# Merge phase: heads of the weight blocks moved from GpSimd to ScalarE, modulation columns moved to the loading queue

### What does this kernel compute?

```python
def adaln(cvec, w_mod, b_mod):
    return jnp.split(jax.nn.silu(cvec) @ w_mod + b_mod, 6, axis=-1)
...
def merge_branches(o, z, rows, cols, hgrn_norm_g, w_a, w_pool, pool_scale, w_b, w_out):
    bn, length = z.shape[:2]
    o_gated = rms_norm(o, hgrn_norm_g).reshape(bn, length, HGRN_WIDTH).astype(z.dtype) * jax.nn.silu(z[..., OG_OFF:P_OFF])
    y_a = o_gated @ w_a
    y_b = pool_branch(z[..., P_OFF:GA_OFF], rows, cols, w_pool, pool_scale) @ w_b
    y = jax.nn.sigmoid(z[..., GA_OFF:GB_OFF]) * y_a + jax.nn.sigmoid(z[..., GB_OFF:IN_COLS]) * y_b
    return y @ w_out
...
    sh1x, sc1x, g1x, sh2x, sc2x, g2x = adaln(c[:, None, :], w_mod, b_mod)
    ...
    new_hx = hx + g1x * merge_branches(ox, zx, rows, GRID_W, hgrn_norm_g, w_a, w_pool, pool_scale, w_b, w_out)
    vx = modulate(rms_norm(new_hx, norm2_g), sh2x, sc2x)
    new_hx = new_hx + g2x * expert_choice_moe(vx, w_router, w_e_gate, w_e_up, w_e_down)
```

### What was edited?

ScalarE makes the heads of the weight blocks, by an activation with Copy, and waits there for the load, for TensorE and for the tail of the block before; GpSimd makes the tails only. The head of block 0's branch A comes after the four `yb` heads in ScalarE's list. The load of a weight block waits for both its tails of two blocks before. The modulation columns are issued by SyncE, those of block 0 before the first output weights and the others between the weights of the next block and the gates; ScalarE's queue no longer carries them. The `zero` tile goes, and the semaphore `pool_set` is folded into `s_bias`.

```diff
--- before.py
+++ after.py
@@ -1233,7 +1233,6 @@
         w_head = sb("w_head", [P, KA, P], F32R)
         w_tail = sb("w_tail", [P, KA, P], F32R)
         gate = sb("gate", [P, 2, T])
-        zero = sb("zero", [P, 1])
         ones = sb("ones", [P, P])
         weighed = sb("weighed", [P, 2, D])
         landing = [stage[:, i, :] for i in range(STAGE)] + [spare[:]]
@@ -1245,12 +1244,12 @@
         s_gate = [sem(f"gate_landed{i}") for i in range(2)]
         act_in = sem("act_in_head")
         v_in = sem("v_in_tail")
-        pool_set = sem("pool_set")
         s_first = sem("first_b_landed")
         s_mod = [sem(f"mod_landed{i}") for i in range(2)]
-        s_bias = sem("bias_landed")
+        s_bias = sem("rows_cleared_bias_landed")
         pe_sum = sem("pe_modulation_summed")
-        pool_w = Steps(ctx, nc, "m_pool_w", ["head_b", "tail_b", "head_a", "tail_a"])
+        act_w = Steps(ctx, nc, "m_act_w", ["b", "a"])
+        pool_w = Steps(ctx, nc, "m_pool_w", ["b", "a"])
         pe_m = Steps(ctx, nc, "m_pe", ["b", "a"])
         v_m = Steps(ctx, nc, "m_v", ["gb", "ga", "sum"], lead=2)
         v_mod = Steps(ctx, nc, "m_v_mod", [f"{part}{k}" for part in "cr" for k in range(KT)])
@@ -1271,7 +1270,7 @@
                 at = m * P if isinstance(m, int) else sp.snap(m * P)
                 lo, hi, w = (0, KT, w_a) if part == "a" else (KT, KA, w_b)
                 if not (isinstance(m, int) and m < 2):
-                    sp.wait_ge(pool_w.sem, pool_w.after(m - 2, "head_a" if part == "b" else "tail_a"))
+                    sp.wait_ge(pool_w.sem, pool_w.after(m - 2, part))
                 landed = s_first if isinstance(m, int) and m == 0 and part == "b" else s_w[slot]
                 sp.dma_start(w_raw[:, slot, lo:hi, :], w[:, :, bass.ds(at, P)]).then_inc(landed, 16)
 
@@ -1285,6 +1284,13 @@
                     sp.wait_ge(v_m.sem, v_m.after(m - 1, "sum"))
                     src = dram["gates"].rearrange("g d t -> (g d t)")[bass.ds(at, P * T)].rearrange("(p t) -> p t", t=T)
                     sp.dma_start(gate[:, g, :], src).then_inc(s_gate[g], 16)
+
+            def load_modulation(j, i):
+
+                for slot, group, part in ((0, 3 + i, "c"), (1, 2 + 3 * i, "r")):
+                    at = group * D + j * MC if isinstance(j, int) else sp.snap(group * D + j * MC)
+                    sp.wait_ge(v_mod.sem, v_mod.after(2 * j + i - 1, f"{part}{KT - 1}"))
+                    sp.dma_start(w_mod[slot], mod_columns[:, :, bass.ds(at, MC)]).then_inc(s_mod[slot], 16)
 
             def load_input(i):
                 if i >= STAGES:
@@ -1301,11 +1307,12 @@
                 load_input(i)
                 if i == STAGES:
                     load_block(1, 1)
-            sp.wait_ge(pool_set, 3)
+            sp.wait_ge(s_bias, 2)
             sp.dma_start(gates[0:1, 0, :], dram["b_mod"][0:1, 2 * D:3 * D]).then_inc(s_bias, 16)
             sp.dma_start(gates[0:1, 1, :], dram["b_mod"][0:1, 5 * D:6 * D]).then_inc(s_bias, 16)
             load_gates(0)
             sp.wait_ge(v_in, KA)
+            load_modulation(0, 0)
             for k in range(HELD):
                 sp.dma_start(landing[4 + k], w_out[:, k, :]).then_inc(s_in[4 + k], 16)
             sp.dma_start(router[:], dram["w_router"].rearrange("a (k p) e -> p (a k) e", p=P)).then_inc(s_in[4], 16)
@@ -1314,6 +1321,7 @@
 
                 if not last:
                     load_block(2 * j + i + 1, 1 - i)
+                load_modulation(j, i)
                 load_gates(2 * j + i)
 
             ahead(0, 1)
@@ -1326,29 +1334,18 @@
         @block.gpsimd
         def _(pool):
             pool.sem_inc(pool_w.sem, pool_w.credit)
-            pool.memset(zero[:], 0.0).then_inc(pool_set, 1)
-            pool.memset(ones[:], 1.0).then_inc(pool_set, 1)
-            pool.memset(gates[:], 0.0).then_inc(pool_set, 1)
-            pool.wait_ge(pool_set, 1)
-
-            def split_block(m, i, landed):
+            pool.memset(ones[:], 1.0).then_inc(s_bias, 1)
+            pool.memset(gates[:], 0.0).then_inc(s_bias, 1)
+
+            def split_tail(m, i):
                 for part, lo, hi in PARTS:
-                    if isinstance(m, int) and m == 0 and part == "b":
-                        pool.wait_ge(s_first, 16)
-                    else:
-                        pool.wait_ge(s_w[i], landed)
-                    pool.wait_ge(pe_m.sem, pe_m.after(m - 1, part))
-                    pool.tensor_tensor(w_head[:, lo:hi], w_raw[:, i, lo:hi], zero[:].unsqueeze(2).broadcast_to([P, hi - lo, P]),
-                                       ALU.add).then_inc(pool_w.sem, 1)
-                    pool.wait_ge(pool_w.sem, pool_w.after(m, "head_" + part))
+                    pool.wait_ge(act_w.sem, act_w.after(m, part))
                     pool.tensor_tensor(w_tail[:, lo:hi], w_raw[:, i, lo:hi], w_head[:, lo:hi].bitcast(F32),
                                        ALU.subtract).then_inc(pool_w.sem, 1)
 
-            split_block(0, 0, 16)
-            split_block(1, 1, 32)
-            with pool.Fori(1, KT // 2) as j:
+            with pool.Fori(0, KT // 2) as j:
                 for i in range(2):
-                    split_block(2 * j + i, i, 32 * j + 16 * (i + 1))
+                    split_tail(2 * j + i, i)
 
         @block.tensor
         def _(pe):
@@ -1356,7 +1353,7 @@
 
             def branch(m, slot, part, first):
                 lo, hi, ps = (0, KT, ps_a) if part == "a" else (KT, KA, ps_b)
-                pe.wait_ge(pool_w.sem, pool_w.after(m, "tail_" + part))
+                pe.wait_ge(pool_w.sem, pool_w.after(m, part))
                 if not first:
                     pe.wait_ge(v_m.sem, v_m.after(m - 2, "sum"))
                 for k in range(lo, hi):
@@ -1376,7 +1373,7 @@
                 for i in range(2):
                     for part in "ba":
                         branch(2 * j + i, i, part, False)
-            pe.wait_ge(pool_set, 3)
+            pe.wait_ge(s_bias, 2)
             pe.wait_ge(v_mod.sem, v_mod.after(KT - 1, f"r{KT - 1}"))
             pe.wait_ge(v_m.sem, v_m.after(KT - 2, "sum"))
             for g, ps in enumerate((ps_a[0], ps_b[0])):
@@ -1391,20 +1388,27 @@
 
         @block.scalar
         def _(act):
+            act.sem_inc(act_w.sem, act_w.credit)
+
+            def split_head(m, slot, parts=PARTS):
+                for part, lo, hi in parts:
+                    if m == 0 and part == "b":
+                        act.wait_ge(s_first, 16)
+                    else:
+                        act.wait_ge(s_w[slot], 32 * (m // 2) + 16 * (slot + 1))
+                    act.wait_ge(pe_m.sem, pe_m.after(m - 1, part))
+                    act.wait_ge(pool_w.sem, pool_w.after(m - 1, part))
+                    act.activation(w_head[:, lo:hi], w_raw[:, slot, lo:hi], ACT.Copy).then_inc(act_w.sem, 1)
+
+            split_head(0, 0, PARTS[:1])
             for i, k in enumerate(ORDER):
+                if i == KA - KT:
+                    split_head(0, 0, PARTS[1:])
                 act.wait_ge(s_in[i % STAGES], 16 * (i // STAGES + 1))
                 act.activation(in_head[:, k, :], landing[i % STAGES], ACT.Copy).then_inc(act_in, 1)
 
-            def load_modulation(j, i):
-
-                for slot, group, part in ((0, 3 + i, "c"), (1, 2 + 3 * i, "r")):
-                    at = group * D + j * MC
-                    act.wait_ge(v_mod.sem, v_mod.after(2 * j + i - 1, f"{part}{KT - 1}"))
-                    act.dma_start(w_mod[slot], mod_columns[:, :, bass.ds(at, MC)]).then_inc(s_mod[slot], 16)
-
-            act.wait_ge(v_in, KA)
-            for m in range(KT):
-                load_modulation(m // 2, m % 2)
+            for m in range(1, KT):
+                split_head(m, m % 2)
             act.wait_ge(v_mod.sem, v_mod.after(KT - 1, f"r{KT - 1}"))
             for k in range(HELD, STAGE + 1):
                 act.dma_start(landing[k - HELD], w_out[:, k, :]).then_inc(s_in[k - HELD], 16)
@@ -1436,7 +1440,7 @@
             for i, k in enumerate(ORDER):
                 v.wait_ge(act_in, i + 1)
                 v.tensor_tensor(in_tail[:, k, :], landing[i % STAGES], in_head[:, k, :].bitcast(F32), ALU.subtract).then_inc(v_in, 1)
-            v.wait_ge(s_bias, 32)
+            v.wait_ge(s_bias, 2 + 32)
 
             def gated(m, i):
                 v.wait_ge(pe_m.sem, pe_m.after(m, "b"))
```

### What did one profiled run look like?

How to read it: one execution, slowest core, us unless ns; L and a number is a source line. 1 busy time by engine, 2 the same in 40 slices (tenths; PEclk the granted TensorE clock), 3 DMA queues, 4 the chain that set the end, 5 groups by cost and what they waited for, 6 DMA issues and landing times. The chain is left out here.

```text
span 1980.3 us, 30531 instructions
## 1 busy us (share of the span) xinstructions
PE 1778.1 (90%) x11747; PEld 1471.0 (74%) x11747; DVE 1316.8 (66%) x1413; ACT 757.0 (38%) x917; POOL 658.1 (33%) x390
## 2 busy tenths in 40 slices
PE   5999999999999999999969979934899999999992
PEld 3788777878788887878757768823788787887872
DVE  5770036465564747474637984584899999999984
ACT  5110112223231323223230005441777777777662
POOL 2353432434251515335324310023043332433423
PEclk8999999999999999999989999966999999999996
DMA  9222310101010101011148753252999999999995
GB/s 319 92 96 95 106 42 23 44 23 50 26 42 21 48 16 48 23 41 48 44 168 278 229 203 116 96 199 75 381 376 381 391 373 392 388 377 391 374 343 191
DMA packets 173007, 345.02 MB, mean 174 GB/s; under 512 B 9143, under 2 KB 99996, under 8 KB 172830
## 3 DMA queue, kind: packets, MB, share of 16 engines
q1 hardware_dynamic: 143780, 285.52, 39.3%
q10 hardware_dynamic: 24570, 42.06, 5.9%
q0 software_dynamic: 4608, 16.78, 3.3%
HBM read 308.68 MB, written 35.65 MB: 174 GB/s over the span
## 5 line engine op out<-in xcount | busy, mean ns | idle before, releaser
L2160 DVE TENSOR_TENSOR e_w_tail<-e_w_raw,e_w_head 128x2048 fp32r<-128x2048 f32 x122 | 272.4, 2282 | 8.3 <-ACT e_w_head L2067 8.3
L2067 ACT ACTIVATE e_w_head<-e_w_raw 128x2048 fp32r<-128x2048 f32 x128 | 236.3, 1904 | 16.1 <-DMA e_w_raw<-in_w_e_gate 8.9
L86 PE MATMUL h_ps_z<-ux_head,h_w_head 128*128 128x512 f32 (+1 forms) x560 | 209.5, 374 | 0.0
L88 PE MATMUL h_ps_z<-ux_head,h_w_tail 128*128 128x512 f32 (+1 forms) x560 | 204.8, 366 | 0.0
L87 PE MATMUL h_ps_z<-ux_tail,h_w_head 128*128 128x512 f32 (+1 forms) x560 | 204.6, 365 | 0.0
L1974 POOL TENSOR_TENSOR e_settled<-e_zero_u 128x1 uint32<-128x1 uint32 x16 | 124.1, 7756 | 233.5 <-DVE e_rows L2199 233.5
L86 PE MATMUL h_ps_z<-ux_head,first_head 128*128 128x512 f32 (+1 forms) x352 | 135.3, 384 | 19.4 <-POOL h_w_tail L765 14.5
L2165 DVE TENSOR_TENSOR e_w_tail<-e_w_raw,e_w_head 128x2048 fp32r<-128x2048 f32 x64 | 143.5, 2284 | 8.1 <-ACT e_w_head L2073 8.1
L763 POOL TENSOR_TENSOR h_w_head<-h_w_raw,h_zeros 128x512 fp32r<-128x512 f32 x54 | 58.6, 1085 | 238.7 <-PE h_ps_z L88 235.3
L88 PE MATMUL h_ps_z<-ux_head,first_tail 128*128 128x512 f32 (+1 forms) x352 | 131.2, 373 | 0.0
L87 PE MATMUL h_ps_z<-ux_tail,first_head 128*128 128x512 f32 (+1 forms) x352 | 131.0, 372 | 0.0
(11 more groups left out here) (307 smaller groups left out, 4348.9 us busy)
## 6 DMA issues: line engine op xcount, KB each, us to landing
e_w_raw<-in_w_e_gate SPq DMA_DIRECT2D x64, 1024.0 KB, 9.9
e_w_raw<-in_w_e_up SPq DMA_DIRECT2D x64, 1024.0 KB, 7.3
e_w_raw<-in_w_e_down SPq DMA_DIRECT2D x64, 1024.0 KB, 7.1
stage<-in_w_mod ACTq DMA_DIRECT2D x16, 1024.0 KB, 5.4
h_w_raw<-in_w_in SPq DMA_DIRECT2D x54, 256.0 KB, 2.9
first_raw<-in_w_in SPq DMA_DIRECT2D x36, 256.0 KB, 2.9
wmod<-in_w_mod SPq DMA_DIRECT2D x8, 1024.0 KB, 10.2
m_gate<-scr_gates SPq DMA_DIRECT2D x16, 512.0 KB, 4.4
```

The costliest lines, as they stand in the source:

```text
L86: pe.matmul(out, w[0], x[0], start=start, stop=False)
L88: return pe.matmul(out, w[1], x[0], start=False, stop=stop)
L2067: act.activation(w_head[:, n % SPLIT], w_raw[:, n % RAW], ACT.Copy).then_inc(act_gu.sem, 1)
L2160: v.tensor_tensor(w_tail[:, n % SPLIT], w_raw[:, n % RAW], w_head[:, n % SPLIT].bitcast(F32), ALU.subtract).then_inc(v_gu.sem, 1)
```

### How long did it take before?

| | us |
|---|---|
| median of 3 runs | 1983.57 (1982.84 to 1985.09) |
| the profiled execution: own time, span | 1982.09, 1980.3 |
| merge phase: first load issued, first weight matmul begins | 1018.9, 1025.3 |
| last weight matmul begins; first matmul of the closing sum | 1168.3; 1175.3 |
| next phase: first load issued | 1185.35 |
| TensorE's granted clock, share of full: 1025 to 1037, 1054 to 1156, 1173 to 1185 | 0.78, 1.00, 0.72 |
| 1105 to 1122: busy TensorE, VectorE, GpSimd, ScalarE | 16.74, 16.36, 6.86, 0.00 of 17.00 |
| median landing of 1 MB of modulation columns / 0.5 MB of `w_a` | 5.4 / 8.9 |

### Did it help?

New time over old: 0.9936, so faster.

| | before | after |
|---|---|---|
| median, us | 1984.33 (4 runs, 1982.84 to 1985.15) | 1972.07 (4 runs, 1970.04 to 1975.56) |
| ratio, 95% interval | | 0.9936 (0.9918 to 0.9954) |
| profiled execution: own time, span | 1982.09, 1980.3 | 1971.57, 1969.8 |
| merge phase, from its first load to the first load of the next phase | 166.46 | 151.93 |

The kernel is 12.3 us faster by the medians, 1968.5 had been predicted. In the two traces the merge phase alone is 14.5 us shorter.

The account below looks back on a forecast made before the run. VectorE, held up by GpSimd, bounds the merge stage, then TensorE would; weight matmuls ending 6 us earlier, a 6.68 us wait gone and a closing sum 2 us shorter make 15 us: 1968.5 us, 8 in 10 between 1964.5 and 1974.5.

Parts of the forecast that it names:

- the way from the loaded weights to their tails: Merge phase, weight blocks: the experiments' rival claim that this shortened way made the gain; no size or chance given.
- How much the hold cost: VectorE's mid-stage block: taking the heads off GpSimd saves 2.5 to 3 of 17.0 us, leaving 14 to 14.5.
- end of the weight matmuls: TensorE in the merge phase: its weight matmuls end about 6 us earlier.
- wait before the closing sum: TensorE after the weight matmuls: its 6.68 us wait for VectorE's last weighing goes.
- closing sum until VectorE reads it: Closing matmuls at the end of the merge phase: they follow at once and should be 2 us shorter.
- 0.6 us in each of seven blocks: TensorE in the merge phase: seven blocks give back about 0.6 us each, 4 us.
- an earlier tail of block 0's weights for branch A: Start of the merge phase: the first large tail comes earlier, worth 1.5 to 2 us.
- The way to the other side: Loading queue: modulation columns 3 us late in six blocks, old wait kept, about 1990 us; slower given 0.03.

### Why was the prediction right?

**What bounded the phase.** I had said that VectorE did, since GpSimd's split operations (the heads and tails of the weight blocks) hold it up, and that without the heads TensorE would. This is what happened, and the holds that went with the heads are the main cause of the gain: when GpSimd was given its head operation back without any use for it, ScalarE's heads and the new order of the loads staying as they were, the kernel took 1983.99 us again (ratio to the kernel before 1.0004, interval 0.9992 to 1.0016). TensorE then waited for VectorE as before, 2.2 us in five waits and 6.8 us before the closing sum, and only 0.2 us for a tail, so the way from the loaded weights to their tails was not what counted. Moving only the modulation columns to the loading queue gave 1983.12 us (0.9996, interval 0.9985 to 1.0007), nothing. Moving only the heads gave 1975.61 us (0.9947, interval 0.9929 to 0.9966), most of the gain.

The hold is seen operation by operation. Timeline of the kernel before, GpSimd and VectorE:

```profile
1133.77 1.23 DVE L1449 TENSOR_TENSOR y<-m_gate 128x1024 f32 x1
1134.76 1.99 POOL L1341 TENSOR_TENSOR m_w_head<-m_w_raw,m_zero 128x1024 fp32r<-128x1024 f32 x1 [6.28 <-PE m_ps_a L88]
1134.91 1.99 DVE L1430 TENSOR_SCALAR m_weighed<-stage,csil 128x256 f32 x1
...
1136.83 2.40 POOL L1344 TENSOR_TENSOR m_w_tail<-m_w_raw,m_w_head 128x1024 fp32r<-128x1024 f32 x1
1136.94 4.13 DVE L1432 SCALAR_TENSOR_TENSOR m_weighed<-stage,csil,m_weighed 128x256 f32 x4
```

An operation that takes 0.35 us alone lasts 1.99 us, until 0.15 us after GpSimd's has ended. The Trainium skill, page "SBUF — State Buffer", section "SBUF: two separate sides", describes a port pair shared by GpSimd and some operations of VectorE that is an exclusive lock: whoever starts first has it for the whole instruction, and the other "fully blocks". The trace agrees: GpSimd's operation begins first, at 1134.76, and VectorE's lasts 1.99 us beside its 1.99 us.

**How much the hold cost.** I had forecast that VectorE's block of 17.0 us would lose 2.5 to 3 us and take 14 to 14.5. Successive blocks of the kernel after begin at 1082.88, 1097.45, 1112.14, 1125.74 and 1137.94: 14.6, 14.7, 13.6 and 12.2 us. The first two are just above what I said; in the last two GpSimd's tail fell more and more beside the operations that read PSUM, which it doesn't hold up. All are below TensorE's pace of 16.32 us (two of its branches A had ended, by ScalarE's heads that wait for them, at 1100.74 and 1117.06), so the difference has no effect on the end.

**The sum.** Counted from the first load of the phase, with the last weight matmul taken to end 0.23 us, one matmul's pace, after it begins:

| step | predicted | measured in the two traces |
|---|---|---|
| end of the weight matmuls | 6 us earlier | 149.6 to 144.1, 5.5 |
| wait before the closing sum | 6.7 gone | 6.8 to 0, 6.8 |
| closing sum until VectorE reads it | 2 shorter | 9.3 to 7.1, 2.2 |
| in all | 15 | 14.5 |

The wait before the closing sum, from the view of TensorE's waits in the kernel before (total, times, longest; this view counts the last matmul as ending later, so 6.7), beside its other waits for VectorE:

```profile
PE m_ps_a L1385 <- issue: 6.7, 1, 6.7
...
PE m_ps_b L86 <- DVE y L1449: 2.5, 5, 1.1
```

The view names nothing that ended the long wait; the program waits there for VectorE's last weighing, which the timelines show ending at 1175.23, just ahead of the closing sum at 1175.34:

```profile
1171.11 4.12 DVE L1432 SCALAR_TENSOR_TENSOR gate_rows<-stage,csil,gate_rows 128x256 f32 x8
...
1175.34 3.75 PE L1385 MATMUL m_ps_a<-gate_rows,m_ones 128*128 128x512 f32 x4 [6.68 <-issue]
1178.89 2.25 PE L1385 MATMUL m_ps_b<-gate_rows,m_ones 128*128 128x512 f32 x4
```

In the kernel after neither wait is there; what is left between 1040 and 1172 is 1.0 us for a tail of the inputs and 0.8 us for a tail of block 2. The closing sum became shorter because TensorE came to it without a pause. Before, after 6.7 us of idle time, its granted clock was 0.50 over 1175 to 1179, the lower of its two levels (1.2 GHz); in the kernel after, where it came from the weight matmuls without idle time, the clock was 0.98 over 1165.8 to 1173, nearly all at the upper one (2.4 GHz). Its eight matmuls of 512 columns went from 3.75 and 2.25 us to 1.88 and 1.88. The four other kernels bear this out: the first four of these matmuls took 3.75 us in the two that came to them after 6.7 and 6.8 us of idle time, and 1.88 us in the two that came without any.

**Where the small steps were off.** The 6 us of the first line were added up from 0.6 us in each of seven blocks, 4 us, and 1.5 to 2 us for an earlier tail of block 0's weights for branch A, the first large one. The 4 us came, but not in that way. Rows of TensorE in the kernel before, at the beginnings of blocks 2, 3 and 4:

```profile
1066.50 0.49 PE L86 MATMUL m_ps_b<-m_in_head,m_w_head 128*128 128x512 f32 x1 [0.80 <-POOL m_w_tail L1344]
...
1084.24 0.50 PE L86 MATMUL m_ps_b<-m_in_head,m_w_head 128*128 128x512 f32 x1 [1.14 <-DVE y L1449]
...
1101.17 0.50 PE L86 MATMUL m_ps_b<-m_in_head,m_w_head 128*128 128x512 f32 x1 [0.32 <-DVE y L1449]
```

From the beginning of block 2 to the end of the weight matmuls TensorE took 102.0 us before and 98.1 after. Of these 4.0 us, 1.4 lie in block 2, which took 17.74 us, 0.5 to 0.7 in each of the next four, and 0.1 in the last. Blocks 0 and 1 had no wait for VectorE's `y` to give back. The large share of block 2 comes from VectorE's late start: its `y` of block 1 was ready 65.3 us after the first load before and 61.3 us after. That seven times 0.6 us came out right is thus partly luck.

Up to the beginning of block 2, TensorE gained 1.6 us (47.6 to 46.0 us after the first load), at the low end of what I gave the earlier tail, and for a reason that I had not seen. The tail itself ended 2.3 us earlier (17.5 and 15.2 us). But branch A of block 0 began only 1.2 us earlier (1036.42 - 1018.89 = 17.53 and 1038.07 - 1021.70 = 16.37), for it now waited 1.71 us for the input tails of VectorE instead of 3.11 us for GpSimd, and inside that branch it waited for an input tail once more, 1.01 us. Against that stands the clock: it was 0.57 over 1036 to 1040 before, mostly the lower level (1.2 GHz), behind the idle 3.11 us, and 1.00, the upper one, over 1038 to 1040 after, behind the idle 1.71 us.

**Why 1972 and not 1968.5.** The forecast was 15 us off the kernel before. The phase gave 14.5 us, the medians 12.3, the profiled executions 10.5. In the traces the other 4 us lie outside the phase, where the code is the same: the phase began at 1018.89 in the kernel before and at 1021.70 in the kernel after (2.8 us), and what follows it took 795.0 and 796.2 us (1.2 us). In the four further kernels, all with the same code ahead of the phase, it began at 1021.98, 1027.76, 1021.32 and 1023.35. So the start varies by up to 9 us between single executions, and 14.5 us lies within the interval of the measured ratio, which is 9 to 16 us. Whether some of the 2 us between 14.5 and 12.3 is a real cost elsewhere stays open; nothing in the runs needs one. So of the 3.6 us by which 1972.07 lies above the forecast, the phase accounts for 0.5, and 0.8 comes from the kernel before, whose median was 1983.57 us when I forecast and 1984.33 beside the kernel after; the remaining 2.3 us are that open difference.

**The way to the other side.** I had feared that in one queue the columns would come late in each block. VectorE waited for them once in the kernel after, 5.2 us ahead of the second weighing, and this did no harm, as VectorE had time to catch up. That the columns moved at all matters little: with them left on ScalarE's queue, among the heads, the phase took 154.18 us instead of 151.93, because heads stood behind an issue that waits for VectorE, and TensorE waited 2.7 us for tails instead of 0.8; and with the first of them behind the output weights it took 152.25 us.

### What carries over to other kernels?

Before work is taken from an engine that looks idle (GpSimd was busy 41.7 of 102 us), ask which of its operations lie beside operations of VectorE, and take VectorE's undisturbed block, here the last one with 11.7 us, as the measure of what the hold costs. Where two engines can do the same work, give it to the one that holds nobody up: ScalarE's head of the same 128x1024 takes 1.06 us, and the trace shows no hold beside it. Starting an engine that is bound by such holds earlier gains little where its lead moves it beside more of them: with the modulation columns moved alone, a lead of 5.4 us at the first weighing was 0.5 us after the second gating. And heads should not stand in a list behind an issue that waits for another engine.

### What did the hardware show beyond that?

Which VectorE operations are held differs. Timeline of the kernel after, one GpSimd tail and two operations of VectorE:

```profile
1134.52 2.42 POOL L1343 TENSOR_TENSOR m_w_tail<-m_w_raw,m_w_head 128x1024 fp32r<-128x1024 f32 x1 [10.01 <-ACT m_w_head L1401]
1134.83 1.21 DVE L1451 TENSOR_TENSOR m_gate<-m_ps_a,m_gate 128x1024 f32<-128x1024 f32 x1
1136.18 1.83 DVE L1453 TENSOR_TENSOR y<-m_gate 128x1024 f32 x1
```

The one that reads PSUM and SBUF keeps its 1.21 us with GpSimd in the middle of its own, the next, with both inputs in SBUF, lasts 1.83 instead of 1.22 and ends about 1 us after GpSimd does. The section "SBUF: two separate sides" of the Trainium skill's page "SBUF — State Buffer" names operations of VectorE with two inputs in SBUF, and those in a 2-port mode, as the ones that need the shared pair; the trace agrees.

ScalarE's heads do not hold VectorE up. Timelines of the kernel after:

```profile
1129.66 4.12 DVE L1436 SCALAR_TENSOR_TENSOR gate_rows<-stage,csil,gate_rows 128x256 f32 x8
1133.38 1.06 ACT L1401 ACTIVATE m_w_head<-m_w_raw 128x1024 fp32r<-128x1024 f32 x1 [10.25 <-PE m_ps_a L88]
...
1158.15 4.12 DVE L1436 SCALAR_TENSOR_TENSOR gate_rows<-stage,csil,gate_rows 128x256 f32 x8
```

The eight operations that GpSimd holds up elsewhere (5.7 to 5.8 us in mid-stage before) take 4.12 us with a ScalarE head beginning beside the last of them, as they do at 1158.15 with nothing beside them.

The code ahead of the phase is the same in six kernels, and yet the phase began between 1018.89 and 1027.76 us after the start. A difference of two spans of 2 or 3 us is not to be put down to a phase unless the phase itself shows it.
